# Feed-forward network of a diffusion backbone layer: last two groups summed in PSUM, final norms' squares on ScalarE, five weight buffers from group 17, last tile in parts

## What was changed

- Groups 30 and 31: their second products are accumulated in the same PSUM bank (four matmuls of group 30, then four of group 31), tile by tile over all eight banks, and VectorE adds the result to `MO` once, not twice.
- Groups 15 and 31: the sum of squares of a finished tile comes from ScalarE (Square with an accumulator, four blocks a tile) and a short reduction on VectorE, in place of VectorE's `bn_stats`. Of unit 0's tiles two are scaled within group 15, the other six between the squares of group 17.
- Weight loads from `("ff1", 17, 0)` on use five buffers, two of them in `A_W`; GpSimd does unit 0's residual adds after the loads `("ff2", 16, 1)`, `("ff1", 18, 1)` and `("ff2", 17, 0)`.
- The very last tile is scaled in two parts (768 and 1280 columns), its residual is added by GpSimd and VectorE, and it is stored in two parts.

```diff
--- before.py
+++ after.py
@@ -196,6 +196,7 @@
     GF = words(A_H1 + 6144, 2048)
     RING2 = [words(A_RING + i * 2048, 2048) for i in range(2)]
     FFP = [words(A_TAIL + i * 2048, 2048).bitcast(BF16) for i in range(3)]
+    FFP += [words(A_W + i * 2048, 2048).bitcast(BF16) for i in range(2)]
     XT = [RING2[0], GF]
     XF = RING2
     MIX = [RING2[1], ATV[1].bitcast(F32)]
@@ -266,6 +267,16 @@
             ff1_pieces(G + 1)
         ff2_pieces(G)
     FIDX = {name: i for i, (name, _) in enumerate(fsrc)}
+
+
+    fbuf, fold, held = [], [], {0: -3, 1: -2, 2: -1}
+    for p in range(len(fsrc)):
+        if p == FIDX["ff1", 17, 0]:
+            held[3], held[4] = -2, -1
+        k = min(held, key=held.get)
+        fbuf.append(k)
+        fold.append(held[k])
+        held[k] = p
 
 
     sems = {}
@@ -1569,17 +1580,20 @@
         if p == 2:
             gm = C("back_dve")
             e.wait_ge(gm.sem, gm["mg", 15])
-        if p >= 3:
-            (k3, G3, h3), _ = fsrc[p - 3]
+        if fold[p] >= 0:
+            (k3, G3, h3), _ = fsrc[fold[p]]
             used = C("ff1_pe") if k3 == "ff1" else C("ff2_pe")
             e.wait_ge(used.sem, used["last", G3, h3])
-        C("ffp_%d" % (p % 3), 16).inc(e.dma_start(out=FFP[p % 3], in_=src, max_dma_last_dim=PACKET), p)
+        elif fbuf[p] >= 3:
+            used = C("ff1_pe")
+            e.wait_ge(used.sem, used["last", 15, 1])
+        C("ffp_%d" % fbuf[p], 16).inc(e.dma_start(out=FFP[fbuf[p]], in_=src, max_dma_last_dim=PACKET), p)
 
     def ff_ready(e, name):
         p = FIDX[name]
-        ld = C("ffp_%d" % (p % 3), 16)
+        ld = C("ffp_%d" % fbuf[p], 16)
         e.wait_ge(ld.sem, ld[p])
-        return FFP[p % 3].rearrange("p (k n) -> p k n", k=16 if name[0] == "ff1" else 4)
+        return FFP[fbuf[p]].rearrange("p (k n) -> p k n", k=16 if name[0] == "ff1" else 4)
 
     def xrows(src, t):
         return src[t * 128:(t + 1) * 128, :]
@@ -1621,7 +1635,10 @@
                         e.wait_ge(pe_.sem, pe_["tr", 14, 3])
                     load_x1(e, n, t)
             for t in range(8):
-                store_y(e, n, t)
+                if (n, t) == (1, 7):
+                    store_last(e)
+                else:
+                    store_y(e, n, t)
                 if t + 2 < 8:
                     sty = C("st_y_%d" % (t % 2), 16)
                     e.wait_ge(sty.sem, sty["fin", n, t])
@@ -1642,6 +1659,14 @@
         po, sty = C("ffn_pool"), C("st_y_%d" % (t % 2), 16)
         e.wait_ge(po.sem, po["y", n, t])
         sty.inc(e.dma_start(out=xrows(y_out[n], t), in_=XF[t % 2][:, :]), ("fin", n, t))
+
+    def store_last(e):
+
+        po, dv, sty = C("ffn_pool"), C("ffn_dve"), C("st_y_1", 16)
+        e.wait_ge(po.sem, po["y", 1, 7])
+        sty.inc(e.dma_start(out=xrows(y_out[1], 7)[:, 0:768], in_=XF[1][:, 0:768]))
+        e.wait_ge(dv.sem, dv["y7"])
+        sty.inc(e.dma_start(out=xrows(y_out[1], 7)[:, 768:2048], in_=XF[1][:, 768:2048]), ("fin", 1, 7))
 
     def pool_back(e):
         dv, done = C("back_dve"), C("back_pool")
@@ -1654,14 +1679,17 @@
             e.wait_ge(ld.sem, ld["res", i])
             e.wait_ge(dv.sem, dv["mg", i])
             done.inc(e.tensor_tensor(out=XT[i % 2][:, :], in0=XT[i % 2][:, :], in1=MIX[i % 2], op=ALU.add), ("x1", i))
-        first = FIDX["ff1", 17, 0]
+        behind = {("ff2", 16, 1): (0, 1), ("ff1", 18, 1): (2, 3, 4), ("ff2", 17, 0): (5, 6, 7)}
         for p in range(2, len(fsrc)):
             ff_load(e, p)
-            if first <= p < first + 4:
-                for t in (2 * (p - first), 2 * (p - first) + 1):
-                    pool_fin(e, 0, t)
-        for t in range(8):
+            for t in behind.get(fsrc[p][0], ()):
+                pool_fin(e, 0, t)
+        for t in range(7):
             pool_fin(e, 1, t)
+        ld, dv, done = C("ld_x_1", 16), C("ffn_dve"), C("ffn_pool")
+        e.wait_ge(ld.sem, ld["fin", 1, 7])
+        e.wait_ge(dv.sem, dv["fin", 1, 7, 0])
+        done.inc(e.tensor_tensor(out=XF[1][:, 0:768], in0=XF[1][:, 0:768], in1=MO[7][:, 0:768], op=ALU.add), ("y", 1, 7))
 
     def pool_fin(e, n, t):
         done, dv, ld = C("ffn_pool"), C("ffn_dve"), C("ld_x_%d" % (t % 2), 16)
@@ -1715,10 +1743,11 @@
             flip(i - 1)
         pe_ff1(e, 0)
         flip(15)
-        for G in range(NG):
-            if G + 1 < NG:
-                pe_ff1(e, G + 1)
+        for G in range(NG - 2):
+            pe_ff1(e, G + 1)
             pe_ff2(e, G)
+        pe_ff1(e, NG - 1)
+        pe_ff2_pair(e, NG - 2)
 
     def pe_ff1(e, G):
         done, ac, res = C("ff1_pe"), C("ffn_act"), C("back_act")
@@ -1769,6 +1798,37 @@
                 done.at["last", G, 0] = done.n
         done.at["last", G, 0] = done.at.get(("last", G, 0), done.n)
         done.at["last", G, 1] = done.n
+
+    def pe_ff2_pair(e, G):
+
+        done, ac, dv = C("ff2_pe"), C("ffn_act"), C("ffn_dve")
+        e.wait_ge(dv.sem, dv["sq", G, 7])
+        wv = {}
+
+        def part(g, t, nb):
+            if (g, nb // 2) not in wv:
+                wv[g, nb // 2] = ff_ready(e, ("ff2", G + g, nb // 2))
+            w = wv[g, nb // 2]
+            for cc in range(4):
+                mm = e.matmul(PS[(4 + 4 * t + nb) % 8][:, :], lhsT=AT[g][:, cc, t * 128:(t + 1) * 128],
+                              rhs=w[:, cc, (nb % 2) * 512:(nb % 2 + 1) * 512], start=(g == 0 and cc == 0), stop=(g == 1 and cc == 3))
+            return mm
+
+        for t in range(8):
+            for nb in range(4):
+                if t == 0:
+                    e.wait_ge(dv.sem, dv["f", G - 1, 28 + nb])
+                elif t == 1:
+                    e.wait_ge(ac.sem, ac["relu", G + 1, 4 + nb])
+                else:
+                    e.wait_ge(dv.sem, dv["f", G + 1, 4 * (t - 2) + nb])
+                part(0, t, nb)
+                if t:
+                    done.inc(part(1, t, nb), (G + 1, 4 * t + nb))
+            if t == 0:
+                e.wait_ge(dv.sem, dv["sq", G + 1, 7])
+                for nb in range(4):
+                    done.inc(part(1, t, nb), (G + 1, nb))
 
     def act_back(e):
         done, dv, pe_ = C("back_act"), C("back_dve"), C("back_pe")
@@ -1828,10 +1888,8 @@
                     e.wait_ge(p2.sem, p2[G, n])
                     f.inc(e.activation(out=MO[t][:, nb * 512:(nb + 1) * 512], in_=PS[4 + n % 4][:, :], func=AF.Copy),
                           ("f", G, n))
-            if G == 15:
-                act_fin(e, 0, range(8))
-            if G == 31:
-                act_fin(e, 1, range(8))
+            if G % 16 == 15:
+                act_fin(e, G)
 
     def back_ht(e, i, groups, done, pe_):
 
@@ -1858,11 +1916,26 @@
             e.wait_ge(p1.sem, p1[G, i])
             done.inc(e.activation(out=RT[n % 4], in_=PS[n % 4][:, :], func=AF.Relu), ("relu", G, i))
 
-    def act_fin(e, n, tiles):
+    def act_fin(e, G):
+
         done, dv = C("ffn_act"), C("ffn_dve")
-        for t in tiles:
-            e.wait_ge(dv.sem, dv["ms", n, t])
-            act_root(e, done, 16 + t * 8, ("root", n, t))
+        for t in range(8):
+            for nb in range(4):
+                e.wait_ge(dv.sem, dv["f", G, 4 * t + nb])
+                if t:
+                    e.wait_ge(done.sem, done.at["sqf", G, t - 1, nb])
+                done.inc(e.activation(out=RT[nb], in_=MO[t][:, nb * 512:(nb + 1) * 512], func=AF.Square,
+                                      accum_out=BNS[:, t, nb, 0:1]), ("sqf", G, t, nb))
+                if nb == 0 and t:
+                    fin_root(e, G, t - 1)
+        fin_root(e, G, 7)
+
+    def fin_root(e, G, t):
+        done, dv = C("ffn_act"), C("ffn_dve")
+        col = 16 + t * 8
+        e.wait_ge(dv.sem, dv["ms", G // 16, t])
+        done.inc(e.activation(out=smcol(col + 3), in_=smcol(col + 2), func=AF.Sqrt, bias=EPSC[:, 0:1], scale=1.0 / 2048.0),
+                 ("root", G // 16, t))
 
     def dve_back(e):
         done, ac, pe_ = C("back_dve"), C("back_act"), C("back_pe")
@@ -1902,9 +1975,9 @@
             if G == 16:
                 for i in range(8):
                     dve_sq(e, 17, (i,))
-                    if i % 2:
-                        dve_fin(e, 0, 4 + i // 2)
-            if G % 16:
+                    if i < 6:
+                        dve_fin(e, 0, 2 + i)
+            if G % 16 and G != 30:
                 dve_sums(e, G)
 
     def dve_sq(e, G, ii):
@@ -1922,27 +1995,41 @@
         n_unit = G // 16
         if G % 16 == 1:
             e.wait_ge(ac.sem, ac["f", G - 1, 31])
+        before = 29 if G == 31 else G - 1
         for n, (t, nb) in enumerate(ff2_order(G)):
             fsl = MO[t][:, nb * 512:(nb + 1) * 512]
             e.wait_ge(p2.sem, p2[G, n])
             if G % 16 >= 2:
-                e.wait_ge(done.sem, done.at["f", G - 1, ff2_order(G - 1).index((t, nb))])
-            done.inc(e.tensor_tensor(out=fsl, in0=PS[4 + n % 4][:, :], in1=fsl, op=ALU.add), ("f", G, n))
-            if G % 16 == 15 and nb == 3:
-                dve_fin_stat(e, n_unit, t)
```

(41 more changed lines are left out.)

## The program it belongs to

```python
def trunk_layer(x, mod, h0_f, h0_b, p):
    ...
    x = x + gate_m * rmsnorm(mix, p["g_post_mix"])
    h = rmsnorm(x, p["g_pre_ffn"]) * (1.0 + scale_f) + shift_f
    f = jnp.square(jax.nn.relu(h @ p["w_ff1"])) @ p["w_ff2"]      # 2048 -> 8192 -> 2048
    x = x + gate_f * rmsnorm(f, p["g_post_ffn"])
    return x, hf, hb
```

## Baseline

| what | us |
|---|---|
| time, median of 3 | 3148.12 |
| profiled execution, its own time | 3151.09 |
| its span (core 7, the slowest) | 3149.5 |
| spans of the 8 cores | 3120.5 to 3149.5 |
| TensorE busy (matmul) | 2724.7 (87%) |
| VectorE busy | 1790.8 (57%) |
| ScalarE busy | 713.3 (23%) |
| GpSimd busy | 657.5 (21%) |
| L1765, second product of the FFN: busy, idle before | 902.4, 52.6 |
| L1740, first product of the FFN: busy, idle before | 892.5, 7.3 |

### One profiled run, no edit

The page is one execution under the profiler, slowest core; times in us unless marked ns, Lnnn a source line. Parts: engine busy times, 40 slices in busy tenths (PEclk is TensorE's granted clock), DMA queues, the critical chain, the costliest instruction groups (busy, mean ns, idle before and its releaser), DMA issues.

```text
span 3149.5 us, 44323 instructions; the slowest of 8 cores (3120.5 to 3149.5 us)
## 1 busy us (share of the span) xinstructions
PE 2724.7 (87%) x14899; PEld 1310.8 (42%) x14899; DVE 1790.8 (57%) x2671; ACT 713.3 (23%) x1249; POOL 657.5 (21%) x569
## 2 busy tenths in 40 slices
PE   2416979989767899999999999997799999999994
PEld 1216534444322444444444444443344444444441
DVE  7765344788858666434544545456634545455458
ACT  2237323333335444321000010000210010000100
POOL 3625312355533222100000000001300000000004
PEclk9998989999878999999999999999999999999997
DMA  9985788888673533555455445444654344344434
GB/s 229 209 207 165 146 157 160 174 177 163 139 195 67 174 134 121 135 79 79 73 77 80 74 75 81 75 74 106 181 127 79 70 80 81 72 76 81 75 73 187
DMA packets 134967, 378.47 MB, mean 120 GB/s; under 512 B 20752, under 2 KB 60496, under 8 KB 122720
## 3 DMA queue, kind: packets, MB, share of 16 engines
q0 software_dynamic: 54640, 207.63, 40.1%
q1 hardware_dynamic: 80112, 168.02, 16.4%
HBM read 508.18 MB, written 75.04 MB: 185 GB/s over the span
## 4 chain that ended last, share of the span: by engine, by line
PE 68%; DVE 11%; DMA 8%; issue 5%; POOL 4%; ACT 2%; SPq 1%; DVEq 0%; POOLq 0%; ACTq 0%
PE PS L1740 27%; PE PS L1765 26%; PE PS L1688 3%; PE PS L1038 2%; DMA SB<-w_ada 2%; PE PS L573 2%; PE PS L1049 2%; PE PS L1057 1%; POOL SB L1656 1%; POOL SB L441 1%; DVE SB L1944 1%; DMA ys<-SB 1%; DVE SB L1930 1%; DMA xpos<-SB 1%; DMA SB<-ub 1%
## 5 line engine op out<-in xcount | busy, mean ns | idle before, releaser
L1765 PE MATMUL PS<-SB 128*128 128x512 bf16 x4096 | 902.4, 382 | 52.6 <-DVE SB L1930 40.6
L1740 PE MATMUL PS<-SB 128*128 128x512 bf16 x4096 | 892.5, 380 | 7.3 <-ACT SB L1859 4.2
L1930 DVE TENSOR_TENSOR SB<-PS,SB 128x512 f32<-128x512 f32 x960 | 656.2, 691 | 143.3 <-DVE SB L1930 117.9
L1765 PEld LDWEIGHTS PS<-SB 128*128 128x128 bf16 x4096 | 402.8, 99 | 547.1 <-issue 73.8
L1918 DVE TENSOR_TENSOR SB<-SB 128x512 bf16<-128x512 f32 x256 | 185.3, 726 | 760.8 <-ACT SB L1859 760.8
L1740 PEld LDWEIGHTS PS<-SB 128*128 128x128 bf16 x4096 | 400.8, 98 | 493.5 <-issue 12.6
L1859 ACT ACTIVATE SB<-PS 128x512 f32<-128x512 f32 x256 | 152.4, 598 | 1458.2 <-PE PS L1740 1458.2
L1576 POOL DMA_DIRECT2D SB<-w_ff x128 | 91.5, 715 | 1616.9 <-PE PS L1740 797.7
L1688 PE MATMUL PS<-SB 128*128 128x512 bf16 x1024 | 226.9, 382 | 7.9 <-DMA SB<-w_out 7.9
L433 PE MATMUL PS<-SB 128*128 128x2 bf16 x1536 | 53.4, 164 | 123.4 <-DMA SB<-w_ada 123.4
L1688 PEld LDWEIGHTS PS<-SB 128*128 128x128 bf16 x1024 | 100.9, 99 | 128.6 <-issue 13.2
(11 more groups left out here) (188 smaller groups left out, 2368.4 us busy)
## 6 DMA issues: line engine op xcount, KB each, us to landing
SB<-w_ff POOLq DMA_DIRECT2D x128, 1024.0 KB, 9.7
SB<-w_ada POOLq DMA_DIRECT2D x96, 512.0 KB, 10.8
SB<-xp SPq DMA_DIRECT2D x16, 1024.0 KB, 5.1
ys<-SB SPq DMA_DIRECT2D x16, 1024.0 KB, 4.1
yp<-SB SPq DMA_DIRECT2D x16, 1024.0 KB, 3.9
SB<-rec SPq DMA_DIRECT2D x32, 386.0 KB, 5.8
rec<-SB SPq DMA_DIRECT2D x16, 516.0 KB, 4.1
SB<-xs SPq DMA_DIRECT2D x8, 1024.0 KB, 38.5
```

The costliest lines, as they stand in the source:

```text
L1740: mm = e.matmul(PS[(G * 8 + i) % 4][:, :], lhsT=wv[:, k, (cc % 2) * 128:(cc % 2 + 1) * 128], rhs=HTU[u][k][:, th * 512:(th + 1) * 512], st ...
L1765: mm = e.matmul(PS[4 + n % 4][:, :], lhsT=AT[G % 2][:, cc, t * 128:(t + 1) * 128], rhs=wv[:, cc, (nb % 2) * 512:(nb % 2 + 1) * 512], start ...
L1930: done.inc(e.tensor_tensor(out=fsl, in0=PS[4 + n % 4][:, :], in1=fsl, op=ALU.add), ("f", G, n))
```

## On the chip

Change in run time: -0.88%.

The kernel took 3121.24 us against 3148.34 us of the kernel before on the same chip, a ratio of 0.9912 (95% interval 0.9897 to 0.9927): 27 us faster. The profiled execution took 3120.74 us, its slowest core (core 6) 3119.1 us, and its cores lie between 3082.5 and 3119.1 us.

A forecast was written before the change was run, and what follows sets the result against it. The prediction took VectorE, not TensorE, to bound the kernel where the change acts. It summed 35 us at the end and 8 us in the middle to 43 us, giving 3105 us, with 3092 to 3117 as the range.

The forecast's parts named there:

- 35 us at the end: After group 30's second product starts: summing both groups in PSUM relieves VectorE's adds; kernel ends near 3114, 35 us less.
- 8 us in the middle: Groups 15 and 16, change of units: about 6 us from earlier residual adds, some 2 from weights there earlier.
- 9 us a tile: Unit 0's residual adds, after group 15: eight tiles through two buffers at about 9 us each end near 2270, not 2276.0.
- TensorE's end: Groups 30 and 31: 256 matmuls summed in PSUM need 55.9 us, so TensorE ends near 3096.6 instead of 3124.0.
- the load of x for tile 7: Last tile: buffer free only after tile 5's add, store and reload, near 8 us past TensorE's end; then 9 us more.
- a gain of 6 us: Group 16's evictions wait for unit 0's residual adds; these end near 2270 instead of 2276.0, gaining about 6 us.
- 2 more for the weights: Middle of the kernel: some 2 us gained from weights that are there earlier.
- about 35 were forecast: Group 15, 50.7 us to 2215.2: with ScalarE's squares near 4 us a tile it ends near 2200.
- the strongest one put down: Slower kernel: squares hold VectorE at 8 us a tile in both groups, residual chain ends near 2300; about 3155 us; slower 0.02.
- The extra weight buffers gave nothing elsewhere: Outside the middle and the end: the extra weight buffers were to give nothing.

## Afterwards

### Why the prediction was wrong

The prediction said 3105 us, 43 us faster, from 3092 to 3117; the kernel took 3121.2 us, 27 us faster. The direction was right, and both terms of the sum, 35 us at the end and 8 us in the middle, were too large. Both failed at the chain of a unit's residual adds through two buffers, in which a buffer's turn is the add of one tile, its store and the load of the tile two further on. At the end the forecast counted a single turn of it, as if the turns before kept TensorE's pace; in the middle it counted the whole chain, but at 9 us a tile where it took 10.7.

**The main cause of the gain: the eight residual adds of unit 1 start 28 us sooner, 22 us of it by the sum in PSUM (the pair).** With groups 30 and 31 summed tile by tile, tile 0 is complete after one eighth of the matmuls of both groups. Its residual add starts 15.8 us after group 30's second product begins, 43.8 us in the kernel before (3084.74 - 3040.93), and 37.4 us when the change is made without the pair. From that first add to the end of the core it is 66.6 us with the whole change, 64.8 us before and 64.6 us without the pair. So the start differs by 28 us and the rest by 2. The rest is alike by chance: before the change every add waits for VectorE (8.0 us a tile), after it every add from the third on for its load (8.4 us a tile). Without the pair the kernel took 3144.0 us (ratio 0.9985), so all that the change does besides brings some 5 us (interval 0 to 10), and the pair the other 22 or so.

**TensorE's end was forecast rightly, and it wasn't the end that counts.** The prediction gave the two groups' 256 matmuls 55.9 us without waits; they took 55.4 us. It then put the load of x for tile 7 near 8 us after TensorE's last matmul and the kernel's end 9 us behind that, some 17.5 us in all. It was 18.2 us until x had landed and 27.0 us in all. The chain that ended last, in the kernel after, shows the step that was left out. Columns: start, length, what ran; this is the buffer of the odd tiles:

```profile
3059.36 4.54 POOL SB L1698
...
3063.96 7.92 DMA yp<-SB
...
3071.93 6.33 DMA SB<-yp
...
3078.46 4.52 POOL SB L1698
...
3083.04 5.86 DMA yp<-SB
...
3088.96 6.37 DMA SB<-yp
...
3095.52 4.51 POOL SB L1698
...
3100.09 4.96 DMA yp<-SB
...
3105.11 5.11 DMA SB<-yp
```

From tile 1's add to the landing of tile 7's x three turns take 50.9 us (3059.36 to 3110.22): 19.1, 17.1 and 14.7 us, while TensorE makes two tiles in 13.8 us. The prediction counted the last of them only, behind an add of tile 5 that keeps TensorE's pace. But the two turns before it had fallen 8.5 us behind that pace (36.2 us from tile 1's add to tile 5's, not 27.7), and that is nearly the whole error after TensorE's end (17.5 us forecast, 27.0 measured). By the median transfers of the kernel before (store 4.2, load 5.5 us) a turn would take some 14.5 us; so of the 8.5 us some 1.4 come from the two buffers alone, and some 7 from stores and loads that took longer than those (an estimate from these rows). With two more residual buffers for unit 1 the adds followed TensorE at 6.9 us, the end fell by 10.7 us, and the kernel took 3113.3 us (ratio 0.9884, interval 0.9867 to 0.9902).

**The stores took longer than before the change, most of all the one issued closest behind a load.** The median store of this stretch took 4.2 us in the kernel before and 6.1 us in the kernel after, for the same 1 MB. In the kernel before a store was issued 3.7 to 4.2 us after the load ahead of it. In the kernel after, the three stores of the chain above were issued 0.9, 2.3 and 2.6 us after one and took 7.9, 5.9 and 5.0 us: the closer to the load, the longer. But tile 0's store, with no load ahead of it, took 5.6 us too, where it took 4.2 us before the change. That the load makes the store longer is read from this and was not isolated by a run.

**The middle: group 15 lost 21 us of waits and stalls, and group 16 took them back.** The prediction saw that group 16's evictions wait for unit 0's residual adds, and that these would start only after group 15. It gave the chain 9 us a tile, some 70 us, and a gain of 6 us, and 2 more for the weights. Group 15's second product fell from 50.8 to 29.8 us (about 35 were forecast: ScalarE's squares keep TensorE's pace and do not reach 4 us a tile), group 17's first from 32.6 to 27.6 us, and group 16's second rose from 45.2 to 70.6 us: 128.4 us before, 128.0 us after. On the profiled core the eight adds took 85.2 us from 2190.24 to 2275.46, 10.7 us each, the step of the forecast that failed here. The change had also held their start back: the first add came 31.2 us after the start of group 15's second product, 16.2 us in the kernel before, where it ran within group 15. The waits for weights (4.0 and 3.1 us before) did vanish, but the first of them lay in front of the last add and was hidden behind it. No run leaves out the two extra weight buffers alone, so what their earlier loads cost the chain isn't known. The whole middle of the change could be left out: with its end alone the kernel took 3123.7 us, ratio 0.9918 against 0.9912.

Two further runs show that it is this chain. With unit 0's first two adds done without waiting for group 15 the middle fell to 117.5 us, the eight adds taking 83.5 us from a start 13.7 us sooner, and the kernel took 3110.3 us (ratio 0.9863, interval 0.9826 to 0.9900). With four residual buffers in both units the middle was 111.9 us and the kernel took 3094.0 us (ratio 0.9823, interval 0.9806 to 0.9841), 18 to 19 us less than with the four in unit 1 alone; the eight adds took 70.1 us. TensorE still waits 19 to 25 us there. A part of it is the order of SyncE's program, in which each store stands behind a load that waits for the store before: tiles 2 and 3 were stored 12.2 and 23.7 us after their adds had ended. Another part is the length of the stores, up to 17.7 us while weights are loaded, 4.2 us at the end of the kernel before. How the waits divide between the two stays open: no run tells them apart.

**What was right.** No slower outcome came near: the strongest one put down had ScalarE's squares hold VectorE at 8 us a tile, and in group 15 four squares took 3.45 us (2164.54 to 2167.99), TensorE's own pace for a tile. The extra weight buffers gave nothing elsewhere: between the two places both kernels need 745.9 us (medians of eight cores).

### What to carry to other kernels

Where results leave through a few buffers that are stored and reloaded, work out the time of one turn (here add 4.5, store 5 to 8, load 5 to 6.4 us: 15 to 19 us for two tiles) and multiply it by the number of turns; compare that with the pace of the engine that feeds them before calling an engine's end the kernel's end. A wait that is removed ahead of such a chain comes back behind it unless the chain starts sooner or has more buffers. The gain of summing two groups in PSUM shows in when the first tile was complete: its add came 22 us sooner, and from there to the end the kernel took no less time than without the sum. No run has the early order without the saved adds, so the two were not told apart.

### What the runs showed of the hardware that I had not expected

VectorE's scaling of a 128x2048 float tile takes 2.35 us alone, and 5.55 us when it starts while GpSimd adds: in the kernel after it began at 3070.68, 1.1 us into GpSimd's add, which ended at 3074.08, and was over at 3076.23, 2.15 us after it. GpSimd's add kept its 4.5 us. It also goes the other way round: at 2215.91, 0.3 us after the start of a scaling, which took 2.35 us, GpSimd began an add that took 6.43 us. VectorE's adds with one operand in PSUM kept their 0.69 us during such an add. The Trainium skill, page "SBUF — State Buffer", section "SBUF: two separate sides", says that the port pair of the two engines is an exclusive lock, held for a whole instruction by the engine that starts first, and that the other "fully blocks"; by the numbers above, the trace agrees. With four residual buffers for unit 1 GpSimd's adds fell between the seven whole-tile scalings of that unit, and these took 2.35 us each.

TensorE's granted clock followed its waits. In the second product of group 16 it came in bursts of 8 matmuls with 4 to 11 us of waiting before each, and most of them took 3.57 us, 0.45 us a matmul and twice the 0.218 us of a run without waits. The granted clock of such a burst (2233.26 to 2236.83) was 0.52 of full speed, near the lower of its two levels, 1.2 and not 2.4 GHz; in group 17's first product, with no wait before or in it, it was 1.00. It cost little here: each burst was followed by a wait for the next residual add, and only the last 56 matmuls of the group, 12.2 us at the higher level, took 13.5 to 15.1 us on the cores where they ran in one piece.
